# An eight-core encoder layer: order of loads and of vector and scalar work around its second projection stage

### What is the reference?

```python
h = rms_norm(x, ln_g[i])
proj = h @ w_in[i]
qa, ka, va, ga, qb, kb, vb, gb = jnp.split(proj, list(SPLITS), axis=-1)
qa = rms_norm(qa.reshape(B, S, N_HEADS_A, HEAD_DIM), qn_a[i]) * scale
ka = rms_norm(ka.reshape(B, S, N_HEADS_A, HEAD_DIM), kn_a[i])
va = va.reshape(B, S, N_HEADS_A, HEAD_DIM)
ya = mixture_of_dilations(qa, ka, va, rel_bias).reshape(B, S, D_A)
qb = apply_rope(rms_norm(qb.reshape(B, S, N_HEADS_B, HEAD_DIM), qn_b[i]), cos, sin) * scale
kb = apply_rope(rms_norm(kb.reshape(B, S, N_KV_B, HEAD_DIM), kn_b[i]), cos, sin)
vb = vb.reshape(B, S, N_KV_B, HEAD_DIM)
yb = gqa_dense_blocks(qb, kb, vb)
y = jnp.concatenate([ya * jax.nn.silu(ga), yb * jax.nn.silu(gb)], axis=-1)
x = x + y @ w_out[i]
x = x + (p[i] @ w_ple[i]) * jax.nn.sigmoid(x @ w_pgate[i])
```

### What was edited?

Five moves; no computation is added, removed or resized. (1) The slices of steps 0 and 1 of stage 2 are loaded ahead of the constants, and ScalarE issues the first three loads of token rows behind its high halves for those steps, no longer inside stage 1. (2) On VectorE, the rotary tables and the bias table are made in step 0 of stage 2 and no longer ahead of the copies of stage 1's banks. (3) On ScalarE, within a step the roots of an item come first, then the high halves, then the squares of rows; in step 7 the squares of item 7 come ahead of the copies of the dense keys and values, and the roots of items 6 and 7 ahead of the gates (which use another function, Silu); VectorE's sums of item 7 move to step 7 with them. (4) GpSimd converts the one-hot table two of its own slices later (behind four instead of two). (5) GpSimd's zeroing of padding comes first in its unit.

```diff
--- before.py
+++ after.py
@@ -562,9 +562,11 @@
                 if c0 == KA:
                     sp.dma_start(x_raw(k, 0, SEQ), xT[k * P:(k + 1) * P, :]).then_inc(x_in[k], 16)
                 load_slice(s)
+            for s in range(S_GATES, STEPS[1].stop):
+                load_slice(s)
             for dst, src, arrived in constants:
                 sp.dma_start(dst, src).then_inc(arrived, 16)
-            for s in range(S_GATES, S_OUT + 2):
+            for s in range(STEPS[1].stop, S_OUT + 2):
                 load_slice(s)
             sp.wait_ge(strip_add, 3)
             sp.dma_start(strip_t.ap(), strip_s[:, :]).then_inc(strip_out, 16)
@@ -659,7 +661,7 @@
                 gp.tensor_tensor(pTr[:, 1], pTs[:, :, :], pTr[:, 0].bitcast(F32), ALU.subtract).then_inc(p_split, 1)
 
             for s in range(S_GATES, S_VA):
-                if s == S_GATES + 2:
+                if s == STEPS[2].stop:
                     gp.wait_ge(bias_in, 48)
                     gp.tensor_copy(onehot[:, :], onehot_in[:, :]).then_inc(onehot_set, 1)
                 if by_pool(s):
@@ -668,6 +670,8 @@
             for s in range(S_OUT, S_OUT + EARLY):
                 split_slice(s)
             for u in range(UNITS):
+                if u in (NB - 1, NB):
+                    zero_pad(u - NB + 1)
                 if u >= 2:
                     ot_add(u - 2)
                 if u % 4 == 3 and u >= 7:
@@ -676,8 +680,6 @@
                     divide_gate(u // 4)
                 if u == 0:
                     zero_pad(2)
-                if u in (NB - 1, NB):
-                    zero_pad(u - NB + 1)
                 if u == 8:
                     split_p()
                 if u in SPLIT_AT:
@@ -728,12 +730,12 @@
                     act.wait_ge(x_in[k], 16)
                     act.activation(x_part(0, k, 0, SEQ), x_raw(k, 0, SEQ), ACT.Copy, scale=gT[:, k:k + 1])\
                         .then_inc(x_hi, 1)
-                    if k >= KT - ROW_BUFFERS:
-                        load_rows(k - KT + ROW_BUFFERS)
                 hi_slice(s)
             for step in range(2):
                 for s in by_act(STEPS[step]):
                     hi_slice(s)
+            for m in range(ROW_BUFFERS):
+                load_rows(m)
 
 
             for m in range(0, 8, 2):
@@ -785,30 +787,29 @@
                                    scale=rstd[:, 0:1]).then_inc(gate_done, 1)
 
             for step in range(2 * KT):
-                for m in SQUARES.get(step, ()):
-                    square_rows(m)
-                if step == 1:
-                    for s in slices_of(step):
-                        hi_slice(s)
-                if item_sum_at(step - 1) is not None:
+                if step < KT and item_sum_at(step - 1) is not None:
                     item_rooted(item_sum_at(step - 1))
                 if step == 6:
                     act.wait_ge(stat_sum, 3)
                     act.activation(rstd, msx, ACT.Sqrt).then_inc(x_root, 1)
                 if step == KT - 1:
                     act.wait_ge(rstd_ready, 1)
+                    item_squares(7)
                     kv_out()
-                if step != 1:
-                    for s in slices_of(step):
-                        hi_slice(s)
+                    item_rooted(6)
+                for s in slices_of(step):
+                    hi_slice(s)
+                for m in SQUARES.get(step, ()):
+                    square_rows(m)
                 for m in SQUARES.get(step, ()):
                     if m + ROW_BUFFERS < MT:
                         load_rows(m + ROW_BUFFERS)
                 if step == KT - 1:
+                    item_rooted(7)
                     gates_out()
                 if item_at(step) is not None:
                     item_high(item_at(step))
-                if item_sum_at(step + 1) is not None and step:
+                if item_sum_at(step + 1) is not None and 0 < step < KT - 1:
                     item_squares(item_sum_at(step + 1))
                 if step == KT + 1:
                     act.wait_ge(kb_sum, 1)
@@ -949,8 +950,6 @@
                         lo_slice(0)
                 if s:
                     lo_slice(s)
-            tables()
-            bias_table()
             for step in range(2):
                 for s in by_act(STEPS[step]):
                     lo_slice(s)
@@ -1056,7 +1055,7 @@
             for step in range(2 * KT):
                 if step in STATS and step == 1:
                     row_stats(*STATS[step])
-                if item_sum_at(step) is not None:
+                if item_sum_at(step) is not None and step < KT:
                     item_sums(item_sum_at(step))
                 if item_sum_at(step - 1) is not None:
                     item_normed(item_sum_at(step - 1))
@@ -1069,8 +1068,12 @@
                         lo_slice(s)
                 if step in STATS and step > 1:
                     row_stats(*STATS[step])
+                if step == 0:
+                    bias_table()
+                    tables()
                 if step == KT - 1:
                     vb_low()
+                    item_sums(7)
                     for s in slices_of(step):
                         lo_slice(s)
                 if item_at(step) is not None:
```

### What does the profiler show before the change?

How to read it: one execution, slowest core, us unless ns; L and a number is a source line. 1 busy time by engine, 2 the same in 40 slices (tenths; PEclk the granted TensorE clock), 3 DMA queues, 4 the chain that set the end, 5 groups by cost and what they waited for, 6 DMA issues and landing times.

```text
span 212.7 us, 3109 instructions; the slowest of 8 cores (210.1 to 212.7 us)
## 1 busy us (share of the span) xinstructions
PE 194.5 (91%) x1061; PEld 163.2 (77%) x1061; DVE 156.8 (74%) x268; ACT 133.5 (63%) x250; POOL 67.0 (32%) x94
## 2 busy tenths in 40 slices
PE   7599999999299799999599999999997999999993
PEld 3388888886199679898377887789996999878792
DVE  4486866466991999799699928689868696587942
ACT  2666645342945769979953036579886898464820
POOL 0000000005900223000000399965597997420000
PEclk9889999999859999999969999999999999999999
DMA  5999999999932979634401240028896451489311
GB/s 106 292 281 332 317 312 329 280 217 311 310 123 88 310 202 270 185 99 124 137 0 49 88 153 12 0 60 176 220 244 168 95 140 55 145 172 233 140 49 49
DMA packets 22671, 36.54 MB, mean 172 GB/s; under 512 B 2352, under 2 KB 9264, under 8 KB 22656
## 3 DMA queue, kind: packets, MB, share of 16 engines
q1 hardware_dynamic: 21360, 32.15, 54.8%
q10 hardware_dynamic: 1296, 4.20, 5.5%
HBM read 35.78 MB, written 0.57 MB: 171 GB/s over the span
## 4 chain that ended last, share of the span: by engine, by line
PE 54%; DMA 14%; DVE 11%; ACT 11%; SPq 5%; issue 4%; ACTq 0%; POOL 0%; DVEq 0%
PE ps L1195 10%; PE ps L1197 10%; PE ps L1196 10%; DMA cos_sin<-cs_c_d 7%; PE ps L1350 6%; PE ps L1365 6%; SPq L566 4%; DMA w_loaded<-w_pgate_d 3%; DVE w_low L905 3%; PE ps L1324 3%; DMA w_loaded<-w_in_d 3%; PE ps L1325 3%; PE ps L1257 2%; ACT w_high L697 2%; DVE tab_k L921 1%
## 5 line engine op out<-in xcount | busy, mean ns | idle before, releaser
L1195 PE MATMUL ps<-w_high,hT 128*128 128x512 f32 (+1 forms) x171 | 63.5, 371 | 4.5 <-DVE raw L966 3.4
L1196 PE MATMUL ps<-w_high,hT 128*128 128x512 f32 (+1 forms) x171 | 62.0, 363 | 0.0
L1197 PE MATMUL ps<-w_low,hT 128*128 128x512 f32 (+1 forms) x171 | 62.0, 362 | 0.0
L697 ACT ACTIVATE w_high<-w_loaded 128x512 fp32r<-128x512 f32 x57 | 34.5, 630 | 26.0 <-DMA w_loaded<-w_in_d 16.4
L905 DVE TENSOR_TENSOR w_low<-w_loaded,w_high 128x512 fp32r<-128x512 f32 x57 | 39.4, 725 | 6.6 <-ACT w_high L697 6.3
L1195 PEld LDWEIGHTS ps<-w_high,hT 128*128 128x128 f32 x171 | 33.7, 197 | 10.2 <-DVE raw L966 3.6
L1197 PEld LDWEIGHTS ps<-w_low,hT 128*128 128x128 f32 x171 | 33.7, 197 | 5.0
L1196 PEld LDWEIGHTS ps<-w_high,hT 128*128 128x128 f32 x171 | 33.8, 198 | 4.5
L629 POOL CAST w_high<-w_loaded 128x512 fp32r<-128x512 f32 (+1 forms) x17 | 10.1, 592 | 70.2 <-DMA w_loaded<-w_in_d 49.3
L1113 DVE TENSOR_TENSOR PT<-ps,PT 128x512 fp32r<-128x512 f32 (+1 forms) x32 | 18.4, 618 | 5.1 <-ACT PT L845 5.1
L845 ACT ACTIVATE PT<-ps 128x512 fp32r<-128x512 f32 (+1 forms) x32 | 15.7, 543 | 7.0 <-PE ps L1350 6.6
(11 more groups left out here) (199 smaller groups left out, 369.0 us busy)
## 6 DMA issues: line engine op xcount, KB each, us to landing
w_loaded<-w_in_d SPq DMA_DIRECT2D x48, 256.0 KB, 9.7
x_rows<-x_rows_d ACTq DMA_DIRECT2D x8, 512.0 KB, 6.4
hT_loaded<-xT_d SPq DMA_DIRECT2D x7, 512.0 KB, 12.5
w_loaded<-w_out_d SPq DMA_DIRECT2D x13, 256.0 KB, 3.3
w_loaded<-w_pgate_d SPq DMA_DIRECT2D x13, 256.0 KB, 5.1
U<-strip_scratch SPq DMA_DIRECT2D x8, 216.0 KB, 6.0
w_loaded<-w_in_d SPq DMA_DIRECT2D x8, 128.0 KB, 10.6
U<-strip_scratch SPq DMA_DIRECT2D x8, 128.0 KB, 6.9
```

What stands on the lines that cost most here:

```text
L697: act.activation(high(s), loaded(s), ACT.Copy).then_inc(w_hi, 1)
L1195: pe.matmul(dst, lhs[0], rhs[0], start=first, stop=False, skip_group_check=skip)
L1196: pe.matmul(dst, lhs[1], rhs[0], start=False, stop=False, skip_group_check=skip)
L1197: return pe.matmul(dst, lhs[0], rhs[1], start=False, stop=last, skip_group_check=skip)
```

### How long did it take before?

| what | value |
|---|---|
| median of 3 runs | 215.57 us (214.47 to 215.66) |
| the profiled execution's own time | 214.49 us |
| its span (slowest core) | 212.7 us; cores 210.1 to 212.7 us |
| PE busy | 194.5 us (91%) |
| DVE busy | 156.8 us (74%) |
| ACT busy | 133.5 us (63%) |
| POOL busy | 67.0 us (32%) |
| DMA | 36.54 MB, mean 172 GB/s |
| chain that ended last, by engine | PE 54%, DMA 14%, DVE 11%, ACT 11%, SP queue 5%, issue 4% |

### Faster or slower?

Run time went down by 1.1%.

The changed kernel took 212.82 us (212.19 to 213.44, 4 runs) against 215.35 us (4 runs) for the kernel before: ratio 0.9889, 95% interval 0.9846 to 0.9932. That is 1.1% faster, 2.5 us of the 7 forecast, and just outside the stated range, which ended at 212.8 us.

A forecast was written before the change was run, and what follows sets the result against it. The prediction took TensorE as the bound, held up twice by other engines' order. About 3 us from the start of stage 2 and 4 from its end made about 7, from 215.6 to 208.6 us, range 204.5 to 212.8.

The forecast's parts named there:

- the early stall: Start of stage 2: TensorE waits 3.4 us for a bank VectorE copies out behind the tables; the clock dip costs 2.7 more.
- Where the kernel was bound: Whole kernel: TensorE bounds it, held up twice by work queued in the wrong order on other engines.
- The start of stage 2: First transposes of stage 2: come earlier, about 3 us gained of the first 7.4.
- a new wait of some 5 us: TensorE's first transposes, about 62 us: first norm and strip ready only about 67 to 68, with another clock dip behind.
- The end of stage 2: Item 6's roots moved ahead of gates and table load: 3.0 + 1.6 less about 0.6, so 4 us gained.
- the second stall: End of stage 2: TensorE waits 3.0 us, item 6's roots behind gates and table load; slower clock costs 1.6 more.
- The clock at the end of stage 2: After the 3.0 us wait: 18 us at clock 0.91 lose 1.6 us, counted as regained.
- The way to the other side: Step 0: tables and later token rows delay the first norm past 72 us; about 218 us; slower by over 1%: 0.05.

### Why was the prediction wrong: the early stall went, the late one stayed?

Each item, a block of queries or keys, is passed from engine to engine: ScalarE squares it, VectorE sums, ScalarE takes the root, VectorE norms, TensorE transposes, ScalarE writes the high halves and VectorE the low halves. All that follows is about what stands ahead of these steps in each engine's order.

**The main cause.** The change removed the stall at the start of stage 2 and did not remove the one at its end. TensorE's first transposes of stage 2 came 6.6 us earlier (64.58 us against 71.18, medians of the cores), but 1.3 us of that was lost on the way to the second item and 2.7 us between items 4 and 7 at the end of stage 2, so that 2.6 us arrived at stage 3 and 2.5 us in the time (212.82 us against 215.35). The prediction had it the other way round: 3 us from the start and 4 us from the end.

**Where the kernel was bound: right.** TensorE waited behind operations that stood late in other engines' orders, and its granted clock fell behind the longer waits. In the slowest core of the kernel before the clock was 0.66 from 58 to 66 us; after the change it was 1.00 there.

**The start of stage 2: right in kind, too small.** The prediction said that the tables, moved into step 0 of VectorE, would take about 6 us there and cost TensorE a new wait of some 5 us, and counted 3 us net. With the bias table they took 2.6 us, because VectorE no longer makes them while GpSimd works on weights and on the one-hot table. One operation, before (first) and after, core 0 (ns min/median/max):

```profile
L921 DVE TENSOR_TENSOR tab_k<-cos_sin,gains x4: 413/638/1535, 50.2 to 54.4; 128x256 f32<-128x256 f32 x4
```

```profile
L922 DVE TENSOR_TENSOR tab_k<-cos_sin,gains x4: 417/420/420, 57.3 to 58.6; 128x256 f32<-128x256 f32 x4
```

And the engines in these two stretches, before and after (length; busy us of TensorE's matmuls, its weight loads, VectorE, ScalarE and GpSimd; clock, DMA share, GB/s):

```profile
49.70:54.90 5.20, 4.08 (x20) 3.00 (x18) 5.07 (x11) 2.81 (x6) 4.47 (x7) 1.00 1.01 315
```

```profile
57.10:59.10 2.00, 2.00 (x19) 2.00 (x19) 1.93 (x10) 0.69 (x2) 0.00 (x0) 1.00 0.99 284
```

GpSimd was busy 4.47 of 5.2 us in the first and idle in the second. The slowest of the four, in the kernel before, ran beside one long operation of GpSimd, the conversion of the one-hot table:

```profile
52.65 1.53 DVE L921 TENSOR_TENSOR tab_k<-cos_sin,gains 128x256 f32<-128x256 f32 x1
...
52.63 1.28 POOL L664 CAST onehot<-onehot_in 64x1324 fp32r<-64x1324 f32 x1
```

That the neighbour matters and not the place shows with the loads and ScalarE's order changed and the tables in their old place: in core 0 there, the one such operation beside GpSimd took 0.97 us, the three while GpSimd was idle 0.41 us each. The Trainium skill says in "GPSIMD Engine Reference", section 1, that GpSimd shares its SBUF interfaces with VectorE, with contention when a VectorE instruction has two SBUF inputs; this one has two, and the traces agree, 1.535 us at worst against 0.42. So the duration read from the old place was no price for the new one. The wait for the strip at the first transposes came to about 1.6 us (2.0 in the slowest core), not 5. A wait for an even bank, which ScalarE copies out, was not in the prediction's sum: 0.6 to 2.5 us in five cores of the kernel before. It went too, but for 0.2 us in one core.

**Which move made that gain.** Two moves together, and neither alone. With only the loads in the new order the kernel was 1.9% slower than before: the token rows land later, and ScalarE's first root stood behind the squares of three of them. On one chip, in core 1, the root's table load came at 68.34 us with the new loads and at 63.00 with the old. With only ScalarE's new order within the steps the time was the same (ratio 1.0005). With both it was 0.8% faster, and the first transposes came at 63.67 us. The place of the tables, which the prediction made the cause of the early stall, adds little: with the tables put back the changed kernel's first transposes still came at 64.19 us (64.58 with them moved), though TensorE waited again for the odd bank in five of eight cores, 0.3 to 3.7 us. The gain was then 0.5% in place of 1.1%, with intervals that overlap. The two moves on GpSimd were not run alone.

**Lost between the first items, not foreseen.** TensorE reached its first transposes sooner, but ScalarE had still to write two slices and square a token row ahead of the item's high halves; the second strip and the second item's transposes follow from these. This stretch grew from 5.49 to 6.75 us. With the row squares cut to a sixteenth of their columns it was 5.49 us again. The prediction counted nothing for it.

**The end of stage 2: the step that failed.** The prediction said that with the roots of item 6 ahead of the gates the second stall "mostly goes", 3.0 + 1.6 less 0.6 us for item 4's low halves. The wait went from 3.0 to 2.6 us, and a new one of 1.3 us for the gates stood beside it. Item 4's low halves need ScalarE's high halves of item 4, and those still stand behind the gates. TensorE waits for these low halves before it transposes item 6, whose transposes go into the bank of item 4 (`item_lo` in `transpose_item`), and VectorE's order was left as it was, so that item 6's norm stands behind them too. ScalarE's timeline after the change, core 0:

```profile
90.52 0.61 ACT L751 ACTIVATE sq<-raw 64x512 f32<-64x512 f32 x1
...
94.23 0.39 ACT L758 ACTIVATE small<-small 128x8 f32<-128x8 f32 x1
...
96.41 0.30 ACT L758 ACTIVATE small<-small 64x8 f32<-64x8 f32 x1 [0.75 <-DVE small L983]
96.73 1.28 ACT L786 ACT_TABLE_LOAD   x1
98.03 1.27 ACT L786 ACTIVATE gates<-ps,small 128x512 f32<-128x512 f32 x2
99.18 1.19 ACT L766 ACTIVATE KTA<-ps 64x512 fp32r<-64x512 f32 x2
```

VectorE's, and TensorE's transposes of item 6, in the same core:

```profile
100.40 1.39 DVE L1010 TENSOR_TENSOR KTA<-ps,KTA 64x512 fp32r<-64x512 f32 x2 [2.83 <-ACT KTA L766]
101.82 0.20 DVE L993 RECIPROCAL small<-small 128x8 f32<-128x8 f32 x1
102.06 0.69 DVE L995 TENSOR_TENSOR raw<-raw,small 128x512 f32<-128x512 f32 x1
```

```profile
102.81 0.70 PE L1309 MATMUL ps<-ident,raw 128*128 128x128 f32 x4 [2.62 <-DVE raw L995]
```

Item 6's root was ready at 94.6 us, and its norm began at 101.8. TensorE's wait began at 100.2: 1.6 us of it ran until the low halves of item 4 were done (101.8), where the prediction had put 0.6, and 1.0 us more was the norm behind them, for which it had put nothing. Moving the norm alone ahead would by these rows have left the 1.6. Ahead of the gates stands the moved work (squares 0.61, roots about 0.6, and 0.75 of waiting for VectorE's sums), 1.9 us, to save about 0.9 us behind them.

Three runs bear this out. With these moves taken back the changed kernel's gain was 1.5% in place of 1.1% (the intervals overlap), and the stretch from item 5 to item 6 took 8.23 us in place of 9.15. Alone on the kernel before they made it 0.65% slower (interval 0.2% to 1.1%). And with item 4's high halves put ahead of the gates as well, the wait for item 6's norm disappeared, the wait for the gates rose from 1.3 to 2.4 us, and the gain was 2.2%.

The other 0.7 us of the 1.6 us lost between items 5 and 6 is there without the moves too (8.23 us against 7.55 before). It does not come from TensorE's earlier arrival: with only ScalarE's new order within the steps on the kernel before, TensorE was at item 5 only 0.7 us earlier, and the stretch was 8.23 us there as well, in every core. So it belongs to that order, which brought item 5 forward by 0.7 us and item 6 not at all. Which operation of ScalarE holds it was not tested.

**The clock at the end of stage 2: not recovered.** The prediction counted its 1.6 us as won with the stall. In the slowest core the granted clock was 0.99 from 100 to 108 us and 0.91 from 108 to 126 before; after the change, with two waits in place of one, it was 0.74 and 0.93. The stretch from item 6 to item 7 was 6.1 us in seven of eight cores before; after, it was that in four and 6.8 to 7.0 us in the other four.

**The way to the other side.** The prediction feared that late token rows and tables would delay the first norm past 72 us, "where it stands now", and put the time at 218. The rows say otherwise of the place: before the change the first norm ended at 69.1 us in core 0, and 72 us is where the first transposes stand, which also wait for a strip. With the new loads in the old order of ScalarE the loss came about, for the rows: 218.94 us. The roots ahead of the squares are what kept the changed kernel from it.

### What carries over to other kernels?

When an operation is moved ahead in one engine's order, follow its result to the next engine and read what stands ahead of it there, and list everything else that the waiting engine needs, a free bank too; a root made 7 us early was worth almost nothing while its norm, and the bank, waited for another item's low halves. Loads and the order of the engine that consumes them are one change: a load may be delayed only if nothing urgent stands behind its consumer. And a duration read where two engines ran side by side is not the price of the operation elsewhere.

### What did the runs show of the hardware?

On one chip, on which the kernel with only the loads in the new order was run, the granted clock had a third value beside full and half speed. Core 5, 20 to 40 us (columns as above):

```profile
20.00:40.00 20.00, 20.00 (x78) 16.65 (x77) 16.45 (x24) 13.02 (x19) 0.00 (x0) 0.81 0.95 300
```

TensorE was busy throughout and got 0.81, the same in each quarter of the stretch; on the first chip the kernel before got 1.00 in the same core and stretch. The Trainium skill, "TensorE: Matmul & The Clock Gate", part 1, tells of such a third state, 13/16 of the clock, and says to budget with it for sustained dense matmuls on all cores. This trace agrees with the state, 0.81. Here one chip showed it (mean clock about 0.92) and the others did not (mostly 0.97 to 0.99), with the kernel before run on all of them, so that here it went with the chip. The kernel before took 215.2 us on that chip and 214.7 to 215.4 us on the others: the time did not follow the clock there.

The load of ScalarE's Silu table took 1.28 us, and the gates began 0.02 us behind it. The Trainium skill's page "ScalarE: Activation LUTs", "What ACT_TABLE_LOAD costs", gives about 1.28 us for the load, which agrees, and adds a drain of about 1.38 us; no such gap shows in ScalarE's rows here.
